# Routing stage of an MoE layer on TensorE: ranks, lists and the first gather between the shared expert's products

## The chip, the core and the metric

The kernel runs on one core of one Trainium2 chip. The metric is the device time of one execution in microseconds (us), from the first to the last work of the core. The kernel before was run three times; its median is 1766.47 us.

## The reference, cut to what matters

Two layers are computed, each a mixing sub-layer and a mixture-of-experts (MoE) sub-layer, for 256 tokens of width 1024. The change touches the MoE sub-layer alone: a router picks 8 of 64 experts for each token (from the best 4 of 8 groups), every expert is a SwiGLU network with hidden width 256, and one shared expert of the same size takes every token.

```python
D_MODEL, SEQ, DEPTH = 1024, 256, 2
N_EXPERTS, TOP_K, EXPERT_HIDDEN, SHARED_HIDDEN = 64, 8, 256, 256
...
def swiglu(h, wg, wu, wd):
    return (jax.nn.silu(h @ wg) * (h @ wu)) @ wd

def moe_ffn(h, w_router, router_bias, we_gate, we_up, we_down, ws_gate, ws_up, ws_down):
    scores = jax.nn.sigmoid((hf @ w_router).astype(jnp.float32))
    choice = scores + router_bias.astype(jnp.float32)
    ...
    _, top_idx = lax.top_k(jnp.where(emask, choice, -jnp.inf), TOP_K)
    top_w = jnp.take_along_axis(scores, top_idx, -1)
    top_w = top_w / jnp.sum(top_w, -1, keepdims=True) * ROUTED_SCALE
    ...
    routed = jax.ops.segment_sum(yb.reshape(P, D), row_tok, num_segments=N + 1)[:N]
    shared = swiglu(hf, ws_gate, ws_up, ws_down)
    return (routed + shared).reshape(B, T, D)
```

All products are in float32, or in float32r where the kernel splits a value in an upper and a lower part.

## The kernel before

Each engine has one program, written out by hand in its own block, and the programs meet through semaphores. TensorE (PE), VectorE (DVE), ScalarE (ACT) and SyncE (SP, which issues the weight transfers) matter here. A loop runs over the two layers; in a layer the mixing sub-layer comes first, then the routing stage, then the experts.

**The routing stage, on PE.** After the output projection and the second norm, PE computes the router's logits into bank 5 (16 products of `hT` with `wrt`) and turns the normed tokens into banks 0 to 3 (16 transposes, `htok_full`). Then come the shared expert's gate product into bank 6 and its up product into bank 7: 16 matmuls of 128x256 each, in two halves of 8 (`f` = 0, 1), in the loop `for i in range(2)` at L1497 to L1503. Each ends with an increment of `mix_used`. Then PE waits for `sel_ready` and computes the ranks of each token within its experts (L1506 to L1510: three products of 64 columns with `sel`, two of one column that count an expert's tokens) into bank 4 (`rank_full`). `keep_busy(5, 12)` at L1521 multiplies the identity by itself 12 times into bank 5. Its results aren't used. After `shared_hidden` and `htok_split` follow the first four of the eight output chunks of the shared down product (8 matmuls of 128x256, into banks 0 and 1), the prefix product (one column, bank 5, waits for `lists_in`), the other four chunks, and the list products (three of 32 columns and one of one column, bank 5, wait for `onehot_ready`, tell `list_full`). Then come four gathers of 8 matmuls (`gather`, L1536, with one-hot columns `G` that pick the tokens of the first four experts from `htokH` and `htokL`) into banks 4, 6, 7 and 4, and the first `step` of the experts' loop.

**The same stage on DVE.** It selects the experts (L1018 to L1051, last `sel_ready`), forms the shared expert's hidden values from ACT's silu of bank 6 (`shs`) and bank 7 (L1055 to L1058, `shared_hidden`), takes the lower parts of the tokens (L1061, four instructions, `htok_split`), then waits for `rank_full` and makes positions (L1065, L1066), the first one-hot columns (L1071, `g_ready`), the flags of experts with more than 64 tokens (L1078, L1079, `lists_in`), after the prefix the list's one-hots (L1084 to L1088, `onehot_ready`), and after `list_full` the list as integers (L1092 to L1094, `list_ready`).

**ACT** makes the silu (L638) once `mix_used` says that gate and up products are done, and later copies each gather from its bank to `xg` (L484, `xg_copied`).

**The experts' loop.** 64 experts are taken two at a time, as 32 pairs. In `step` PE computes gate and up products of a pair into bank 5, turns the one-hot columns, gathers the tokens of the pair after the next, adds the last pair's results into banks 0 to 3 (`scatter`), and computes the pair's down product.

**The transfers.** SP issues every weight as a transfer of 1 MB, in the order of its program; an issue that waits holds back all behind it. A ring of six slots holds the mixing weights and the shared expert's three matrices, and afterwards the first pair of experts; a second ring holds the second pair. The first pair's six transfers wait slot by slot for the last use of the mixing weights there (L380), in the order gate, gate, up, up, down, down:

```python
sp.wait_ge(mix_used, l * N_PE + max(range(s, N_MIX, MIXRING)) - N_MOD + 1)
```

By `place` (L289) the second gate waits for the shared gate product, the second up for the shared up product, and the second down for the shared down product. The second pair's six transfers stand behind that one in SP's queue.

## Time and profile before

| what | us |
|---|---|
| median of 3 runs (lowest, highest) | 1766.47 (1765.55, 1767.27) |
| profiled execution, its own time | 1765.09 |
| its span, first to last instruction | 1763.3 |
| PE busy | 1657.4 (94% of the span) |
| DVE busy | 574.7 (33%) |
| ACT busy | 378.4 (21%) |
| HBM read | 526.07 MB, 299 GB/s over the span |

The mean granted TensorE clock is 0.981 of full speed. A line of the timeline gives the start in us from the span's start, the duration, the engine (PE is a matmul, PEld the weight load that overlaps it, SPq an issue of SP), the line of the kernel, the operation, what it writes and reads, and how many instructions are merged; behind it stands the idle time before it and what ended it. One float32 matmul of the program leaves two records, so that x64 stands for the 32 matmuls of the gate and up product. The end of a matmul is modelled, so that lengths on PE are best taken from one start to the next.

### The profile page before, as it was taken

To read this page: it belongs to the slowest core of one execution; us is meant where nothing else is said; L and a number is where in the kernel's file an instruction comes from. 1 tells how busy PE (TensorE), PEld (TensorE's weight loads), DVE (VectorE), ACT (ScalarE), POOL (GpSimd) and SP (SyncE) were. 2 spreads that over 40 slices of the span, in tenths; PEclk is the share of its full clock that TensorE was granted. 3 is DMA by queue.
4 is the path that set the end of the run, shared out by engine and by line. 5 is a ranking of instruction groups with operands and counts; after the bars stand their busy time and mean duration, and the time that the engine had idled before them with its cause. 6 is when DMAs were issued, how large, how long until landed. Compare 5 with 4: busy or idle time off the path is not lost.

```text
span 1763.3 us, 29178 instructions
## 1 busy us (share of the span) xinstructions
PE 1657.4 (94%) x11931; PEld 1216.8 (69%) x11931; DVE 574.7 (33%) x1104; ACT 378.4 (21%) x711; POOL 19.5 (1%) x26
## 2 busy tenths in 40 slices
PE   3998999999999999999988989999999999999997
PEld 2886988766666666666556868887666666666665
DVE  5583865211111111111124847652111111111113
ACT  2131003122222222222121220031222222222222
POOL 0002000000000000000000020000000000000000
PEclk9998999999999999999999999999999999999998
DMA  9988001899999999995649971017999999999952
GB/s 385 343 289 280 1 1 48 324 417 416 415 396 393 401 382 409 394 393 209 254 143 376 322 253 42 1 48 298 417 417 414 396 388 403 395 399 392 394 235 96
DMA packets 128340, 528.17 MB, mean 300 GB/s; under 512 B 11334, under 2 KB 51084, under 8 KB 86668
## 3 DMA queue, kind: packets, MB, share of 16 engines
q1 hardware_dynamic: 124096, 525.47, 76.1%
q10 hardware_dynamic: 4172, 1.68, 0.4%
q8 instruction: 52, 0.85, 0.2%
q14 instruction: 20, 0.16, 0.0%
HBM read 526.07 MB, written 1.05 MB: 299 GB/s over the span
## 4 chain that ended last, share of the span: by engine, by line
PE 87%; DMA 6%; ACT 3%; DVE 3%; issue 1%; SPq 0%; PEld 0%; PEldq 0%; DVEq 0%
PE bank L1189 86%; DMA ring<-in_w_in 3%; ACT scratch L484 3%; PE bank L1192 2%; DMA scratch<-in_x 1%; DVE scratch L921 1%; DMA ring<-in_we_up 1%; DMA ring<-in_w_ada 1%; DVE rstd L743 0%; DVE scratch L942 0%; DVE scratch L939 0%; DVE scratch L940 0%; DVE hT L769 0%; ACT scratch L494 0%; DVE rstd L741 0%
## 5 line engine op out<-in xcount | busy, mean ns | idle before, releaser
L1189 PE MATMUL bank<-scratch 128*64 128x256 f32 (+6 forms) x4104 | 517.6, 377 | 12.8 <-ACT scratch L484 5.9
L1189 PEld LDWEIGHTS bank<-scratch 128*64 128x64 f32 (+2 forms) x4104 | 340.9, 159 | 175.8 <-issue 80.8
L1189 PE MATMUL bank<-ring,scratch 128*64 128x256 f32 (+1 forms) x2800 | 380.7, 427 | 5.8 <-DMA ring<-in_we_up 4.3
L484 ACT COPY scratch<-bank 128x512 f32<-128x512 f32 (+3 forms) x289 | 160.3, 562 | 954.3 <-PE bank L1189 931.1
L1189 PEld LDWEIGHTS bank<-ring,scratch 128*64 128x64 f32 x2800 | 199.7, 138 | 166.9 <-issue 83.2
L1189 PE MATMUL bank<-hT,ring 128*128 128x256 f32 x1184 | 261.2, 380 | 13.7 <-DMA ring<-in_w_in 13.7
L1189 PEld LDWEIGHTS bank<-hT,ring 128*128 128x128 f32 x1184 | 223.4, 190 | 47.4 <-DMA ring<-in_w_in 17.7
L1110 DVE SCALAR_TENSOR_TENSOR y_lower<-bank,scratch,y_upper 128x512 fp32r<-128x512 f32 x128 | 96.1, 751 | 358.9 <-ACT y_upper L666 358.9
L666 ACT ACTIVATE y_upper<-bank,scratch 128x512 fp32r<-128x512 f32 x128 | 88.1, 688 | 268.0 <-PE bank L1189 268.0
L1100 DVE TENSOR_REDUCE scratch<-bank 64x1 f32<-64x2 f32 x64 | 9.7, 151 | 392.0 <-PE bank L1189 392.0
L1189 PE MATMUL bank<-onehots_turned,y_upper 128*128 128x256 f32 x512 | 126.1, 284 | 3.1 <-DVE y_lower L1110 3.1
L1189 PE MATMUL bank<-onehots,htok_upper 128*128 128x256 f32 x512 | 113.6, 303 | 14.3 <-ACT scratch L484 14.3
L1189 PE MATMUL bank<-onehots_turned,y_lower 128*128 128x256 f32 x512 | 125.3, 282 | 0.0
L1189 PE MATMUL bank<-onehots,htok_lower 128*128 128x256 f32 x512 | 102.9, 282 | 0.0
L1189 PEld LDWEIGHTS bank<-onehots_turned,y_upper 128*128 128x128 f32 x512 | 98.2, 192 | 4.9 <-DVE y_lower L1110 4.9
L1189 PEld LDWEIGHTS bank<-onehots_turned,y_lower 128*128 128x128 f32 x512 | 98.2, 192 | 0.0
L1189 PEld LDWEIGHTS bank<-onehots,htok_upper 128*128 128x128 f32 x512 | 78.2, 190 | 28.6 <-ACT scratch L484 28.5
L809 DVE SCALAR_TENSOR_TENSOR scratch<-ring,small,scratch 128x2048 f32<-128x2048 f32 x28 | 65.7, 2351 | 41.4 <-DMA ring<-in_w_ada 41.4
L1189 PEld LDWEIGHTS bank<-onehots,htok_lower 128*128 128x128 f32 x512 | 78.8, 189 | 0.0
L1192 PE MATMUL bank<-con,scratch 128*128 128x128 f32 x348 | 56.8, 288 | 14.6 <-DMA scratch<-in_x 12.4
L1103 DVE TENSOR_TENSOR scratch<-scratch,bank 128x256 f32<-128x256 f32 x64 | 27.0, 422 | 101.5 <-ACT scratch L656 101.5
L1192 PEld LDWEIGHTS bank<-con,scratch 128*128 128x128 f32 x348 | 42.2, 148 | 19.6 <-DMA scratch<-in_x 12.5
(207 smaller groups left out, 956.1 us busy)
## 6 DMA issues: line engine op xcount, KB each, us to landing
ring<-in_we_gate SPq DMA_DIRECT2D x70, 1024.0 KB, 8.0
ring<-in_we_up SPq DMA_DIRECT2D x70, 1024.0 KB, 11.9
ring<-in_we_down SPq DMA_DIRECT2D x70, 1024.0 KB, 9.4
scratch<-in_we_gate SPq DMA_DIRECT2D x64, 1024.0 KB, 8.7
scratch<-in_we_up SPq DMA_DIRECT2D x64, 1024.0 KB, 12.7
scratch<-in_we_down SPq DMA_DIRECT2D x64, 1024.0 KB, 10.1
ring<-in_w_ada SPq DMA_DIRECT2D x48, 1024.0 KB, 9.9
ring<-in_w_in SPq DMA_DIRECT2D x24, 1024.0 KB, 9.7
```

The costliest lines, as they stand in the source:

```text
L484: nc.scalar.copy(out_, in_).then_inc(S[told], 1)
L666: nc.scalar.activation(yH[:, 512 * half:512 * half + 512], bank[6 + half][:, :], ACT.Copy, scale=wslot[:, 0:1]).then_inc(S["y_hi"], 1)
L809: tell(v.scalar_tensor_tensor(total, w, ccol[:, m // 2:m // 2 + 1], total, ALU.mult, ALU.add), "mod_used")
L921: return v.tensor_tensor(dst[:, 3 * g:3 * g + 3, :], bank[b][:, 0:384].rearrange("p (c t) -> p c t", c=C), mask.unsqueeze(1).to_broadcast( ...
L1100: v.tensor_reduce(wslot[0:64, 0:1], bank[7][0:64, 0:2], AX.X, ALU.add)
L1103: tell(v.tensor_tensor(hid, sg, bank[5][:, 256:512].rearrange("p (f s) -> p f s", f=2), ALU.mult), "hid_ready")
L1110: tell(v.scalar_tensor_tensor(yL[:, cols], bank[6 + half][:, :], wslot[:, 0:1], yH[:, cols].bitcast(F32), ALU.mult, ALU.subtract), "y_lo")
L1189: return nc.tensor.matmul(out_, lhsT, rhs, start=start, stop=stop, **kw)
L1192: return nc.tensor.transpose(out_, in_, K("ident", 0, n)[:, 0:n])
```

## The change

On PE, `gate_up` of the shared expert is cut into four calls of 8 matmuls. The rank products come after the gate product, the prefix product between the halves of the up product, and the list products after it. The 12 filler products of `keep_busy(5, 12)` are gone. The first of the four gathers follows, then the whole shared down product in one piece, then the other three gathers. On DVE the product that makes the shared hidden values moves from its place ahead of the lower parts to one behind `onehot_ready`. SP, ACT and the experts' loop have the same programs as before.

```diff
--- before.py
+++ after.py
@@ -1052,10 +1052,6 @@
                 tell(last, "sel_ready")
                 dve.wait_ge(S["sel_ready"], 1)
 
-                dve.wait_ge(S["shared_silu"], 1)
-                dve.wait_ge(mix_used, l * N_PE + N_PE - 1)
-                tell(v.tensor_tensor(shh.rearrange("p f t -> p (f t)"), shs.rearrange("p f t -> p (f t)"),
-                                     bank[7][:, :], ALU.mult), "shared_hidden")
                 for b in range(4):
                     dve.wait_ge(S["htok_copied"], b + 1)
                     tell(v.tensor_tensor(by_eighth(htokL, b // 2, b % 2), in_eighths(bank[b]),
@@ -1088,6 +1084,10 @@
                     last = v.tensor_scalar(onehot[0:64, b, :], K("iota", 0, 64)[:, 0:32], fidx[0:64, b:b + 1],
                                            flags[0:64, b:b + 1], ALU.is_equal, ALU.mult)
                 tell(last, "onehot_ready")
+                dve.wait_ge(S["shared_silu"], 1)
+                dve.wait_ge(mix_used, l * N_PE + N_PE - 1)
+                tell(v.tensor_tensor(shh.rearrange("p f t -> p (f t)"), shs.rearrange("p f t -> p (f t)"),
+                                     bank[7][:, :], ALU.mult), "shared_hidden")
                 dve.wait_ge(S["list_full"], 1)
                 link(v.tensor_copy(oint[:, :], bank[5][0:1, 0:33]))
                 v.tensor_scalar(oexp[:, :], oint[:, :], 2, None, ALU.logical_shift_right)
@@ -1494,44 +1494,30 @@
                         k, n = b % 2 * 4 + i, b // 2
                         last = turn(bank[b][:, i * P:i * P + P], hT[:, k, n * P:n * P + P])
                     last.then_inc(S["htok_full"], 1)
-                for i in range(2):
+                def shared_gate_up(i, f):
+
                     w = mix_wait(pe, l, "shared", i).rearrange("p (k n) -> p k n", k=DC)
-                    for f in range(2):
-                        for k in range(DC):
-                            last = mm(bank[6 + i][:, f * T:f * T + T], w[:, k, f * P:f * P + P], hT[:, k, :],
-                                      k == 0, k == DC - 1)
-                    last.then_inc(mix_used, 1)
-
+                    for k in range(DC):
+                        last = mm(bank[6 + i][:, f * T:f * T + T], w[:, k, f * P:f * P + P], hT[:, k, :],
+                                  k == 0, k == DC - 1)
+                    return last
+
+                shared_gate_up(0, 0)
+                shared_gate_up(0, 1).then_inc(mix_used, 1)
                 pe.wait_ge(S["sel_ready"], 1)
                 mm(bank[4][:, 0:NEXP], K("incl"), sel[:, 0, :])
                 mm(bank[4][:, NEXP:2 * NEXP], K("ones"), sel[:, 0, :], True, False)
                 mm(bank[4][:, NEXP:2 * NEXP], K("incl"), sel[:, 1, :], False, True)
                 mm(bank[4][0:64, 128:129], sel[:, 0, :], K("ones")[:, 0:1], True, False)
                 mm(bank[4][0:64, 128:129], sel[:, 1, :], K("ones")[:, 0:1], False, True).then_inc(S["rank_full"], 1)
-
-
-                def shared_down(chunks):
-                    for c in chunks:
-                        for f in range(2):
-                            last = mm(bank[c // 2][:, c % 2 * T:c % 2 * T + T], w[:, f, c * P:c * P + P], shh[:, f, :],
-                                      c % 2 == 0 and f == 0, True, skip_group_check=True)
-                    return last
-
-                keep_busy(5, 12)
-                pe.wait_ge(S["shared_hidden"], 1)
-                pe.wait_ge(S["htok_split"], 4)
-                w = mix_wait(pe, l, "shared", 2).rearrange("p (k n) -> p k n", k=2)
-                shared_down(range(4))
+                shared_gate_up(1, 0)
                 pe.wait_ge(S["lists_in"], 1)
                 mm(bank[5][0:64, 0:1], K("strict", 0, 64)[:, 0:64], fsum[0:64, :]).then_inc(S["prefix_full"], 1)
-                shared_down(range(4, DC)).then_inc(mix_used, 1)
+                shared_gate_up(1, 1).then_inc(mix_used, 1)
                 pe.wait_ge(S["onehot_ready"], 1)
                 for b in range(3):
                     mm(bank[5][0:1, 0:32], K("ids", 0, 64)[:, b:b + 1], onehot[0:64, b, :], b == 0, b == 2)
                 mm(bank[5][0:1, 32:33], fsum[0:64, :], K("ones", 0, 64)[:, 0:1]).then_inc(S["list_full"], 1)
-
-
-
 
                 def gather(i, b, bk=4):
 
@@ -1608,8 +1594,17 @@
                         last.then_inc(d_used if half else S["y_first_full"], 1)
 
                 pe.wait_ge(S["htok_copied"], 5)
+                pe.wait_ge(S["htok_split"], 4)
                 pe.wait_ge(S["g_ready"], 1)
-                for i in range(4):
+                gather(0, 0, FIRST_BANKS[0])
+                w = mix_wait(pe, l, "shared", 2).rearrange("p (k n) -> p k n", k=2)
+                pe.wait_ge(S["shared_hidden"], 1)
+                for c in range(DC):
+                    for f in range(2):
+                        last = mm(bank[c // 2][:, c % 2 * T:c % 2 * T + T], w[:, f, c * P:c * P + P], shh[:, f, :],
+                                  c % 2 == 0 and f == 0, True, skip_group_check=True)
+                last.then_inc(mix_used, 1)
+                for i in range(1, 4):
                     if i == 3:
                         pe.wait_ge(S["xg_copied"], 1)
                     gather(i, 0, FIRST_BANKS[i])
```

On PE, in the stage from the shared expert's gate product to the list products (`ring` holds weights, `sel`, `fsum`, `onehot` and `shh` lie in `scratch`), this stands before:

```order
L1189 MATMUL bank<-hT,ring 128x256 x16
L315 REGISTER_ALU
L1189 MATMUL bank<-hT,ring 128x256 x16
L1189 MATMUL bank<-scratch,con 128x64 x3
L1189 MATMUL bank<-con,scratch 64x1 x2
L1189 MATMUL bank<-con 128x128 x12
L1189 MATMUL bank<-scratch,ring 128x256 x8
L1189 MATMUL bank<-scratch,con 64x1
L1189 MATMUL bank<-scratch,ring 128x256 x8
L1189 MATMUL bank<-scratch,con 1x32 x3
L1189 MATMUL bank<-con,scratch 1x1
```

and this in the changed kernel:

```order
L1189 MATMUL bank<-hT,ring 128x256 x16
L1189 MATMUL bank<-scratch,con 128x64 x3
L1189 MATMUL bank<-con,scratch 64x1 x2
L315 REGISTER_ALU
L1189 MATMUL bank<-hT,ring 128x256 x8
L1189 MATMUL bank<-scratch,con 64x1
L1189 MATMUL bank<-hT,ring 128x256 x8
L1189 MATMUL bank<-scratch,con 1x32 x3
L1189 MATMUL bank<-con,scratch 1x1
```

The 12 products of `con` alone are gone, the rank products stand 16 matmuls earlier, the prefix lies inside the up product, and the down product (`scratch,ring`) has left this piece. It comes back one gather later, on the same engine directly behind the last row above:

```order
L1189 MATMUL bank<-onehots,htok_upper 128x256 x2
L1189 MATMUL bank<-onehots,htok_lower 128x256 x2
L1189 MATMUL bank<-onehots,htok_upper 128x256 x2
L1189 MATMUL bank<-onehots,htok_lower 128x256 x2
L1189 MATMUL bank<-scratch,ring 128x256 x16
L1189 MATMUL bank<-onehots,htok_upper 128x256 x2
L1189 MATMUL bank<-onehots,htok_lower 128x256 x2
```

Four rows of 2 are one gather; the other three gathers stand behind the 16 matmuls of the down product. On DVE, behind the last step of the selection (`sel_ready`), this stands before:

```order
L1051 TENSOR_SCALAR scratch<-scratch 128x64 x2
L1056 REGISTER_ALU
L1057 TENSOR_TENSOR scratch<-scratch,bank 128x512
L1061 TENSOR_TENSOR htok_lower<-bank,htok_upper 128x8x64 x4
L1065 TENSOR_TENSOR scratch<-bank,scratch 128x128
```

and in the changed kernel, from the first one-hot columns to the list:

```order
L1067 TENSOR_TENSOR onehots<-con,scratch 128x256 x2
L1074 TENSOR_SCALAR scratch<-con,bank 64x3
L1075 TENSOR_REDUCE scratch<-scratch 64x1
L1077 CAST choice_weights<-scratch 128x128
L1078 TENSOR_TENSOR choice_weights<-scratch,choice_weights 128x128
L1080 COPY scratch<-bank 64x1
L1082 TENSOR_TENSOR scratch<-scratch 64x1 x2
L1084 TENSOR_SCALAR scratch<-con,scratch 64x32 x3
L1088 REGISTER_ALU
L1089 TENSOR_TENSOR scratch<-scratch,bank 128x512
L1092 CAST oint<-bank 1x33
```

The product of 128x512 that tells `shared_hidden` (L1057 before, L1089 now) stood behind the selection and stands now ahead of the list; nothing else changes its order on DVE.

## Rows read from the trace of the kernel before

**Rows 1.** Chain of work that ended last, by line, whole span
```profile
PE bank L1189 86%; DMA ring<-in_w_in 3%; ACT scratch L484 3%; PE bank L1192 2%; DMA scratch<-in_x 1%; DVE scratch L921 1%; DMA ring<-in_we_up 1%; DMA ring<-in_w_ada 1%; DVE rstd L743 0%; DVE scratch L942 0%; DVE scratch L939 0%; DVE scratch L940 0%; DVE hT L769 0%; ACT scratch L494 0%; DVE rstd L741 0%
```

**Rows 2.** Chain in order of time, experts' loop: start, us, what
```profile
371.37 15.23 PE bank L1189 x116
...
387.26 15.23 PE bank L1189 x116
```

**Rows 3.** PE's waits, 290 to 800 us: total, times, longest
```profile
PE bank L1189 <- ACT scratch L484: 7.7, 30, 0.8
```

**Rows 4.** Timeline, layer 1, routing stage, PE
```profile
301.49 13.98 PE L1189 MATMUL bank<-hT,ring 128*128 128x256 f32 x64
...
315.30 0.78 PE L1189 MATMUL bank<-scratch,con 128*128 128x64 f32 x6
...
316.33 2.94 PE L1189 MATMUL bank<-con 128*128 128x128 f32 x24
...
319.44 3.32 PEld L1189 LDWEIGHTS bank<-scratch,ring 128*128 128x128 f32 x16 [0.36 <-issue]
...
323.10 0.27 PE L1189 MATMUL bank<-scratch,con 64*64 64x1 f32 x2
...
326.95 0.34 PE L1189 MATMUL bank<-scratch,con 64*1 64x32 f32 x6
...
327.24 0.50 PE L1189 MATMUL bank<-onehots,htok_upper 128*128 128x256 f32 x2
...
332.10 7.13 PE L1189 MATMUL bank<-ring,scratch 128*64 128x256 f32 x64 [0.76 <-ACT scratch L484]
```

**Rows 5.** Timeline, layer 1, routing stage, DVE and ACT
```profile
307.75 0.42 DVE L1051 TENSOR_SCALAR scratch<-scratch 128x64 f32<-128x64 f32 x2
...
315.50 0.60 ACT L638 ACTIVATE scratch<-bank 128x512 f32<-128x512 f32 x1 [11.29 <-PE bank L1189]
...
316.29 0.69 DVE L1057 TENSOR_TENSOR scratch<-scratch,bank 128x512 f32<-128x512 f32 x1 [8.12 <-ACT scratch L638]
...
316.89 2.48 DVE L1061 TENSOR_TENSOR htok_lower<-bank,htok_upper 128x512 fp32r<-128x512 f32 x4
...
320.80 0.15 DVE L1079 TENSOR_REDUCE scratch<-scratch 64x1 f32<-64x3 f32 x1
...
323.96 0.71 DVE L1088 TENSOR_SCALAR scratch<-con,scratch 64x32 f32<-64x32 f32 x3
...
328.50 0.59 ACT L484 COPY scratch<-bank 128x512 f32<-128x512 f32 x1 [12.40 <-PE bank L1189]
...
331.38 0.59 ACT L484 COPY scratch<-bank 128x512 f32<-128x512 f32 x1 [0.37 <-PE bank L1189]
```

**Rows 6.** Timeline, layer 2, same stage, PE and DVE
```profile
1185.79 13.98 PE L1189 MATMUL bank<-hT,ring 128*128 128x256 f32 x64
...
1192.04 0.42 DVE L1051 TENSOR_SCALAR scratch<-scratch 128x64 f32<-128x64 f32 x2
...
1216.40 7.13 PE L1189 MATMUL bank<-ring,scratch 128*64 128x256 f32 x64 [0.77 <-ACT scratch L484]
```

**Rows 7.** Timeline, layer 1, SP's queue (time from first to last issue)
```profile
316.00 11.43 SPq L388 DMA_DIRECT2D ring<-in_we_down  x2
...
328.61 0.92 SPq L388 DMA_DIRECT2D scratch<-in_we_up  x2
```

**Rows 8.** Transfers issued 325 to 345 us: KB each, median us to landing
```profile
scratch<-in_we_up SPq DMA_DIRECT2D x2, 1024.0 KB, 13.1
```

**Rows 9.** Timeline, start of the second pair's gate and up product
```profile
346.13 7.08 PE L1189 MATMUL bank<-scratch 128*64 128x256 f32 x64
```

**Rows 10.** Stretches: us, busy per engine (count), granted clock, DMA share, GB/s
```profile
370.00:384.00 14.00, 13.76 (x108) 9.09 (x109) 1.93 (x4) 2.88 (x6) 0.00 (x0) 1.00 1.02 417
...
847.00:852.00 5.00, 5.00 (x32) 2.77 (x29) 0.00 (x0) 0.34 (x1) 0.00 (x0) 0.70 0.10 39
```

**Rows 11.** Timeline, PE behind the wait of 2.63 us in layer 1's last part
```profile
845.94 5.66 PE L1189 MATMUL bank<-ring,scratch 128*64 128x256 f32 x32 [2.63 <-DMA ring<-in_we_up]
```

## The prediction

> **What bounds the kernel now.** I read the chain of waits first, since it tells on which engine time counts. 86% of the span lies on PE's helper line, 3% on ACT's copies that PE waits for, and no line of a transfer has more than 3% [rows 1]. Then I read the chain in order of time inside the experts' loop: it repeats every 387.26 - 371.37 = 15.89 us, which is one pair of experts, with PE at work for 15.23 us of it [rows 2]. The table of PE's waits from 290 to 800 us has three rows; the greatest is ACT's copy of a gather, 7.7 us in 30 waits, none longer than 0.8 us, and no transfer is in it [rows 3]. So PE alone sets the pace from the routing stage to the end of the experts, and each us that PE saves ahead of the loop should come off the end, in both layers.
>
> The timeline of PE then gives the stage itself [rows 4]. The shared expert's gate and up products start at 301.49, the rank products at 315.30, the fillers at 316.33. The down product's weight load starts at 319.44, the prefix at 323.10, the list products at 326.95, the first gather at 327.24, the first pair of experts at 332.10. From start to pair that is 30.61 us. Layer 2 has 1216.40 - 1185.79 = 30.61 us too [rows 6], so one working serves for both. In these 30.61 us PE does nothing that a later stage needs from 316.33 to 319.44: it multiplies the identity and then waits until DVE has made the hidden values and the lower parts.
>
> **The sum, part by part.** All times are of layer 1.
>
> *The cut of the gate and up products.* 32 matmuls take 315.30 - 301.49 = 13.81 us, so 8 take 3.45 us [rows 4]. The gate product then ends at 301.49 + 6.90 = 308.39.
>
> *The ranks in the middle.* They need the selection, whose last step starts at 307.75 and takes 0.42 us, so it is there at 308.17 [rows 5], 0.2 us ahead of PE. In layer 2 it is 1192.46 against 1185.79 + 6.90 = 1192.69 [rows 6], also in time. I cost this wait at nothing; what covers it is the second half of the gate product, and if the cover were gone by x us, PE would stand for x with the up product queued behind. The ranks take 316.33 - 315.30 = 1.03 us as before [rows 4] and end at 309.42. The first half of the up product ends at 312.87.
>
> *The prefix.* It needs `lists_in`. On DVE the lower parts no longer stand behind the hidden values, so they start at the end of the selection, 308.2. From their start to the end of the flags' sum it was 320.95 - 316.89 = 4.06 us [rows 5]; that gives 312.26, and the ranks that it reads are ready at 309.4, before the lower parts are done. So PE finds it 0.6 us early. The prefix alone takes 326.95 - 319.44 = 7.51 less two halves of the down product of 323.10 - 319.44 = 3.66 each, that is 0.19 us [rows 4]. PE goes on at 313.06 and ends the up product at 316.51.
>
> *The list products.* `onehot_ready` came 324.67 - 323.10 = 1.57 us after the prefix began [rows 4, 5]; now at 312.87 + 1.57 = 314.4, 2 us early. They take 327.24 - 326.95 = 0.29 us [rows 4] and end at 316.80.
>
> *The first gather.* It needs one-hot columns and lower parts, done by 312. Four gathers are copied from 328.50 to 331.38, so one takes 0.96 us [rows 5], and PE is through at 317.76. Its result lies in bank 4, which DVE has read for the last time by 312.3.
>
> *The new wait.* The down product needs the hidden values, which need the whole up product: ACT's silu started 315.50 - 315.30 = 0.20 us after PE's next instruction, DVE's product 0.79 us after the silu, for 0.69 us [rows 4, 5], and PE went on 319.44 - 319.37 = 0.07 us after DVE's last result [rows 4, 5]. From 316.51 this makes 318.26, so PE stands for 0.50 us. The DVE instruction with this result is now queued behind `onehot_ready`, which is no hindrance at 314.4; behind it on DVE stand the list as integers and the second one-hot columns, wanted by PE only at the first pair, 11 us later.
>
> *The down product and the rest.* 2 x 3.66 = 7.32 us give 325.58. The other three gathers: the first copy starts 328.50 - 327.24 = 1.26 us after the first gather, two more follow at 0.96, and PE begins the pair 332.10 - 331.38 = 0.72 us after the last copy starts [rows 4, 5]. 325.58 + 1.26 + 1.92 + 0.72 = 329.48.
>
> So the first pair starts at 329.48 in place of 332.10, **2.6 us earlier in each layer**. The difference says the same: 3.11 us of fillers and waiting go, 0.50 us of waiting comes. Both layers give 5.2 us. The profiled execution took 1765.09 us (span 1763.3) and would take 1759.9. It stood 1.4 us below the median of the runs, 1766.47, and against the median the forecast is **1761.3 us**.
>
> *The transfers.* SP's program is the same, but the slots come free at other times. The up slot comes free at 316.51 in place of 315.30, 1.2 us later. Its weights are wanted in the second half of the first pair's gate and up product, after 329.48 + 3.5 = 333.0, which leaves more than 16 us; even with the 13.1 us that an up took with others ahead of it [rows 8] that is enough. The second down (the later of the two issues that lie 11.43 us apart from 316.00 [rows 7]) and all of the second pair behind it wait for the shared down product, which ends at 325.58 in place of 326.95. So they leave 1.4 us earlier, while PE wants them 2.6 us earlier. Their margin shrinks by 1.2 us. How large is it? The second pair's ups leave from 328.61 to 329.53 [rows 7] and land 13.1 us later in the median [rows 8], at 342.6. PE's product for this pair starts at 346.13 and comes to the ups at half its 7.08 us [rows 9], 349.7. A margin of 7 us falls to nearly 6. Later pairs have no smaller one so long as transfers outrun PE: in the loop 417 GB/s are moved at most [rows 10], at which a pair of 6.29 MB takes 15.1 us against PE's 15.89.
>
> The transfers are also where a rule would make something else of the sum. By the Trainium skill, "DMA: Bandwidth & Descriptors", section "Where 436 GB/s comes from", a transfer from HBM is bound by a core's share of about 358 GB/s; by it the change would be worth the earlier issue alone. Here the trace disagrees, with 417 GB/s in a stretch of 14 us.
>
> *What no row prices.* A wait that is already fulfilled, set between two matmuls of a stream (there are four more such places), shows as no gap between the up product and the ranks at 315.30. The nearest visible gap without a releaser is 0.36 us of the weight load at 319.44 [rows 4]. I take nothing, since the row at 315.30 is the same situation; the other end would be 4 x 0.36 = 1.4 us a layer. In the other direction, the 0.50 us of new waiting could vanish if ACT and DVE answer faster, 1.0 us in all: 1760.3.
>
> **Rivals.** *The transfers pace the loop once PE starts sooner.* For it: the transfer engines' busy share reads 1.02 in the loop [rows 10], so they never rest. Against it: not one of PE's waits there is for a transfer [rows 3], and the margin is near 6 us. If it held, the end would move only with the issue of the second pair, 1.4 us a layer: 1766.47 - 2.7 = 1763.7 us, no difference that counts.
>
> *The clock falls at the down product: slower than before.* The fillers may be what keeps PE's clock at its upper level of 2.4 GHz across the stage. Without them PE comes to a wait, at 317.76, and the 16 matmuls behind it are the place where a lower clock would be paid. The price: where the granted clock was 0.70 in a stretch, with its lower level of 1.2 GHz in part of it [rows 10], 32 records took 5.66 us [rows 11] that take 7.13 / 2 = 3.57 us at full clock [rows 4], 1.59 times as long. On 7.32 us that costs 4.3 us and leaves 1.7 us of loss a layer: 1769.9 us, and with a factor of 2 it would be 1775.9. It decides against the change once more than 2.61 / 0.59 = 4.4 us of work run low. A drop for half as long would make it no difference. Against it: in the experts' loop PE meets waits of up to 0.8 us [rows 3] and the granted clock is 1.00 [rows 10], while the low stretch lies behind a wait of 2.63 us [rows 11]. The new wait is 0.50 us and the fillers' place is taken by products of the same size. By the Trainium skill, "TensorE: Matmul & The Clock Gate", section "A second HAM failure mode: psum-queue depth-cycling", frequent short pauses between groups of matmuls can bring the clock down too; the trace disagrees so far, with 1.00 in a stretch of the loop.
>
> *The routing answers late.* Selection and flags have 0.2 and 0.6 us to spare. Should DVE be 1 us later in both places, PE would lose 0.8 us a layer and the time would be 1762.9. This is the upper edge of the forecast's own case, and bank reads beside matmuls could do it; all DVE durations used here were measured beside matmuls, though.
>
> **How the numbers follow.** About 0.2% (3.5 us) is what a measurement of this kernel can tell from no change; faster means below 1762.9. The forecast's case has 80 in 100, all of it faster. The transfers' case has 9, and a short drop of the clock 6: together 15 for no difference. The long drop has 5, slower. The likeliest is 1761.3 us. The range starts at 1759.3, a us under the 1760.3 of the vanished wait for the scatter of a median (before, it spans 1.7 us), and goes to 1764.1, which takes in the late routing, the four unpriced waits and the transfers' 1763.7; the rest of the short drop and the long one are left out.
>
> **What would show it.** In the profile of the changed kernel, right is: ranks about 6.9 us after the start of the gate product with no wait ahead, no wait ahead of the prefix, about 0.5 us of PE waiting for DVE ahead of the down product, the first pair 28.0 us after the start of the gate product in place of 30.6, the loop still at 15.89 us a pair with no wait for a transfer, and a granted clock of 1.00 throughout the stage. It is wrong if PE waits for the selection or the flags, if the first pairs wait for gate or up weights, if the stretch of the down product shows a clock below 1.00, or if a pair takes longer than before.

## The result and the profile after

| | kernel before | changed kernel |
|---|---|---|
| median of 20 runs each, us | 1765.43 (1759.77 to 1769.60) | 1755.56 (1749.78 to 1765.86) |
| ratio, 95% interval | | 0.9944 (0.9932 to 0.9957) |
| profiled execution, us (span) | 1765.09 (1763.3) | 1750.58 (1748.8) |
| mean granted TensorE clock, profiled execution | 0.981 | 0.987 |

The change is worth 9.9 us, with an interval from 7.6 to 12.0 us, and the forecast was 5.2 us. The direction was right, but the time lies below the range. Runs of one kernel spread over 10 to 16 us here, much more than the three runs that were known beforehand.

The stage itself, in the timeline of PE in layer 1 of the changed kernel, answers to [rows 4]:

```profile
297.26 2.11 PE L1189 MATMUL bank<-hT,ring 128*128 128x256 f32 x9
...
304.17 0.78 PE L1189 MATMUL bank<-scratch,con 128*128 128x64 f32 x6
...
305.20 3.72 PE L1189 MATMUL bank<-hT,ring 128*128 128x256 f32 x16
...
308.85 0.27 PE L1189 MATMUL bank<-scratch,con 64*64 64x1 f32 x2
309.06 3.72 PE L1189 MATMUL bank<-hT,ring 128*128 128x256 f32 x16
...
312.71 0.34 PE L1189 MATMUL bank<-scratch,con 64*1 64x32 f32 x6
...
313.00 0.50 PE L1189 MATMUL bank<-onehots,htok_upper 128*128 128x256 f32 x2
...
314.37 7.14 PE L1189 MATMUL bank<-scratch,ring 128*128 128x256 f32 x32 [0.15 <-DVE scratch L1089]
...
321.16 0.59 PE L1189 MATMUL bank<-onehots,htok_upper 128*128 128x256 f32 x2
...
325.14 7.13 PE L1189 MATMUL bank<-ring,scratch 128*64 128x256 f32 x64 [0.76 <-ACT scratch L484]
```

The stage takes 325.14 - 297.26 = 27.88 us, and 27.87 in layer 2, in place of 30.61. The only wait in it, apart from the one ahead of the pair, is 0.15 us for DVE ahead of the down product. DVE and ACT stand as the forecast had them (timeline of the same stretch, beside [rows 5]):

```profile
303.52 0.42 DVE L1051 TENSOR_SCALAR scratch<-scratch 128x64 f32<-128x64 f32 x2
303.97 2.48 DVE L1057 TENSOR_TENSOR htok_lower<-bank,htok_upper 128x512 fp32r<-128x512 f32 x4
...
307.89 0.15 DVE L1075 TENSOR_REDUCE scratch<-scratch 64x1 f32<-64x3 f32 x1
...
309.72 0.71 DVE L1084 TENSOR_SCALAR scratch<-con,scratch 64x32 f32<-64x32 f32 x3
...
312.81 0.60 ACT L638 ACTIVATE scratch<-bank 128x512 f32<-128x512 f32 x1 [12.83 <-PE bank L1189]
...
313.53 0.69 DVE L1089 TENSOR_TENSOR scratch<-scratch,bank 128x512 f32<-128x512 f32 x1 [3.10 <-ACT scratch L638]
```

The selection ends at 303.94, 0.23 us ahead of the ranks; the flags' sum at 308.04, 0.8 us ahead of the prefix. PE's waits from 280 to 800 us, the table of [rows 3] with its three rows, still know no transfer:

```profile
PE bank L1189 <- ACT scratch L484: 7.9, 31, 0.8
PE bank L1189 <- ACT hT L508: 0.8, 1, 0.8
PE bank L1189 <- DVE scratch L1089: 0.2, 1, 0.2
```

In SP's queue, beside [rows 7], the second down left after the down product, at 321.5, and the second pair's ups from 323.11; the ups landed 13.1 us after their issue as before, at 337.2 in the median:

```profile
313.31 8.62 SPq L388 DMA_DIRECT2D ring<-in_we_down  x2
...
323.11 1.02 SPq L388 DMA_DIRECT2D scratch<-in_we_up  x2
```

```profile
scratch<-in_we_up SPq DMA_DIRECT2D x2, 1024.0 KB, 13.1
```

PE starts the second pair's product at 339.17 and comes to its ups 3.5 us later, at 342.7. The margin is 5.5 us, where the forecast had nearly 6. The loop's stretches are as before too (370 to 384 us, granted clock 1.00, 419 GB/s):

```profile
370.00:384.00 14.00, 13.76 (x114) 9.88 (x112) 2.91 (x7) 3.25 (x7) 0.00 (x0) 1.00 1.02 419
```

So the stage gives 2.73 us a layer, 5.47 in all. To see where the rest of the 14.5 us between the two profiled spans lies, I cut both traces at the same instructions (the second norm of a layer, the gate product, the first pair, PE's return from its wait for the listed expert's weights behind the loop, the norm at the layer's end). These are differences of starts, in us:

```
stretch                                     before    changed   difference
start to second norm, layer 1               292.88    288.68     -4.20
norm to gate product                          8.61      8.58     -0.03
stage, layer 1                               30.61     27.88     -2.73
experts' loop to the listed expert          513.84    512.60     -1.24
listed experts, layer end                    70.42     68.42     -2.00
next layer's mixing part                    260.82    260.28     -0.54
norm to gate product                          8.61      8.59     -0.02
stage, layer 2                               30.61     27.87     -2.74
experts' loop to the listed expert          512.65    512.40     -0.25
listed experts to the last norm              23.26     22.49     -0.77
last norm to the end                         10.99     11.01     +0.02
```

The first 4.20 us lie ahead of anything the change could touch, so they are chance of the two executions: there the kernel before had more of the low clock (a mean granted clock of 0.95 against 0.98). What lies behind the first stage is small and scattered. The two profiles alone can't say whether any of it belongs to the change; the experiments had to.

### The profile page after: what moved, and what is told of

The parts are those of the page before. It is cut to its first block, busy times and chain, and to the rows that moved or that the text cites. A ratio compares the mean times of both kernels' runs of the same rounds, so it can differ in the third digit from the quotient of the medians.

```text
span 1748.8 us, 29082 instructions
## 1 busy us (share of the span) xinstructions
PE 1644.5 (94%) x11883; PEld 1206.8 (69%) x11883; DVE 574.4 (33%) x1104; ACT 377.8 (22%) x711; POOL 19.5 (1%) x26
## 4 chain that ended last, share of the span: by engine, by line
PE 87%; DMA 5%; ACT 3%; DVE 3%; issue 1%; SPq 0%; PEld 0%; PEldq 0%; DVEq 0%
PE bank L1189 86%; DMA ring<-in_w_in 3%; ACT scratch L484 3%; PE bank L1192 2%; DMA scratch<-in_x 1%; DVE scratch L921 1%; DMA ring<-in_we_up 1%; DMA ring<-in_w_ada 1%; DVE rstd L743 0%; DVE scratch L942 0%; DVE scratch L939 0%; DVE scratch L940 0%; DVE hT L769 0%; ACT scratch L494 0%; DVE rstd L741 0%
## 6 DMA issues: line engine op xcount, KB each, us to landing
scratch<-in_we_down SPq DMA_DIRECT2D x64, 1024.0 KB, 10.3
```

## The experiments

Each kernel ran in five rounds beside the kernel before. The list of runs gives a mean granted clock for each. Two theories stood first: **A**, only work and waits of the stage left the path, and the rest is chance; **B**, the change also alters how long the clock is low, by the fillers (B1), by the length of the stage (B2) or by the new order (B3).

**1. The changed kernel again**

> The changed kernel again, beside the kernel before on one chip. The stage from the second norm to the first pair lost 2.76 us a layer between the two profiles, 5.5 in all, while the median fell by 9.9. Theory A (only the stage's work and waits left the path; the rest is where the clock happened to be low in the sampled runs): 5.5 us below the kernel before, and against the low-clock share of each run both kernels lie on lines that are 5.5 us apart. Theory B (the fillers or the new length of the stage also change how often the clock is low elsewhere or in the stage): about 10 us below.

Measured: 1755.99 us (8 runs), ratio 0.9947 (0.9925 to 0.9969), 9.4 us below the kernel before. The upper end of this interval, 5.5 us, touches A. The first comparison's interval, which begins at 7.6 us, leaves A out.

**2. The fillers taken out of the kernel before**

```diff
-                keep_busy(5, 12)
```

> The kernel before without its 12 filler products; PE waits for the hidden values and the lower parts in their place. Theory A (the fillers cover a wait that is there anyway, 3.1 us until the last lower part): same time within 1 us. Theory B1 (the fillers themselves bring the clock down in a share of the runs): about 4 us faster. Opposite theory (the fillers hold the clock up): slower, by up to 4.3 us a layer, with the granted clock below 1.00 at the down product.

Measured: 1766.59 us, ratio 1.0010 (0.9990 to 1.0029). B1 falls: the fillers don't hurt. In the stage they do what a filler is for, as the timeline of PE in layer 1 and the granted clock of a stretch (the field behind the engines) show:

```profile
316.01 5.38 PE L1189 MATMUL bank<-scratch,ring 128*128 128x256 f32 x16 [3.07 <-issue]
```

```profile
317.50:320.50 3.00, 3.00 (x9) 2.37 (x8) 0.41 (x2) 0.00 (x0) 0.00 (x0) 0.50 0.44 178
```

Behind a wait of 3.07 us the clock falls to 1.2 GHz inside the down product, whose first half takes 5.3 us in place of 3.66, and the stage is 32.30 us in both layers instead of 30.61. That is the forecast's rival of the falling clock, in the kernel where it does occur. The 3.4 us of both layers don't show in the whole time: it rose by 1.8 us, and the interval takes in no change. In the changed kernel the wait is 0.15 us, and the stretch of the down product has the full clock:

```profile
313.00:317.00 4.00, 3.85 (x24) 3.39 (x21) 1.79 (x6) 1.00 (x2) 0.00 (x0) 1.00 0.74 271
```

**3. Twice the fillers in the kernel before**

```diff
-                keep_busy(5, 12)
+                keep_busy(5, 24)
```

> The kernel before with 24 fillers in place of 12: they end 2.7 us later, of which 0.3 us lay in the wait, so the stage is longer by 2.3 to 2.6 us a layer. Theory A: 4.7 to 5.2 us slower. Theory B2 (the length of the stage shifts all that follows against something periodic, and so changes the clock's losses later): anything from 0 to 10 us slower, not in step with the work added.

Measured: 1769.92 us, ratio 1.0021 (1.0003 to 1.0040); the stage is 32.85 us. 2.24 us more a layer cost 3.7 us by the ratio, 5.1 by the medians. A fits here; B2 allowed 0 to 10 us and isn't tested by it.

**4. Fillers in the changed kernel: 14, then 17, 8, 22 and 11**

```diff
+                keep_busy(0, 14)
                 pe.wait_ge(S["shared_hidden"], 1)
                 for c in range(DC):
```

> The changed kernel with 14 filler products (3.1 us) behind the first gather, ahead of the wait for the hidden values. The stage is as long as before the change again. Theory A: 5.2 us slower than the changed kernel, that is like the kernel before within 1 us. Theory B1 (the fillers hurt the clock): 10 us slower than the changed kernel. Theory B3 (the excess comes from the new order itself, not from the length or the fillers): 5.2 us slower than the changed kernel and 4 to 5 us faster than the kernel before.

Measured: 1767.66 us, stage 30.62 us. It is 11.7 us above the repeated changed kernel for 5.5 us of work, and level with the kernel before (ratio 1.0006). B1 had 10 us for this run, but it fell in part 2. B3 falls, since the new order with the old length has no advantage. Left were the length, and chance; a further theory, C, the place of the code that follows, came up with part 5.

> The changed kernel with 17 fillers behind the first gather (14 gave 1767.7 us): the stage is 3.40 us a layer longer than changed, 6.8 us in all, and 0.66 us a layer longer than with 14. Theory A (time goes with the work added, what is left is chance of the sample): 1.3 us above the kernel with 14 fillers, near 1768.5 us. Theory B2 (the length of the stage decides how later waits of TensorE meet the clock's changes, so the time of low clock elsewhere is not monotone in the length): the low-clock share is back near that of the changed kernel (0.983 to 0.984 mean granted clock in place of 0.980) and the time is 1755.7 + 6.8 = 1762.5 us, below that with 14 fillers though more is added.

Measured: 1762.60 us, stage 31.28 us. With 0.67 us a layer more work than with 14 fillers the kernel is 5.1 us faster, as B2 had it and against A.

> The changed kernel with 8 fillers there: the stage is 1.42 us a layer longer than changed, 2.8 us in all. Theory A: 1755.7 + 2.8 = 1758.5 us. Theory B2: the low-clock share may be that of the changed kernel or of 14 fillers, so between 1758.5 and 1763 us, with the mean granted clock telling which.

Measured: 1763.51 us (mean 1762.8), stage 29.27 us, 0.5 us above what B2 allowed and 5 us above A.

> The changed kernel with 22 fillers there: 4.5 us a layer longer than changed, 9.0 us in all. Theory A, counted from the changed kernel: 1764.7 us; counted from 14 fillers: 1771.2 us. Theory B2: between 1764.7 and 1769 us, by the mean granted clock.

Measured: 1763.61 us (mean 1765.0), stage 32.40 us, 1.1 us below the lower figure of both theories and 7.6 us below A's count from 14 fillers.

> The changed kernel with 11 fillers: the stage comes to 29.95 us a layer, 2.07 us longer than changed, between those with 8 (29.28) and 14 (30.62). Theory A, counted from the changed kernel: 1755.8 + 4.1 = 1759.9 us. Theory B2: the remainder (mean time less twice the stage) was 1704.3 us with 8 fillers and 1706.0 with 14, against 1700.0 of the changed kernel, so here near 1705 and the time near 1764.9 us. Theory D, that the samples differ by chance: either.

Measured: 1763.78 us, mean 1763.2, stage 29.94 us. B2 said 1764.9 and A 1759.9; the mean's own uncertainty is 0.9 us. It lies on B2's side.

**5. The same lengths in the old order**

```diff
-                keep_busy(5, 12)
+                keep_busy(5, 17)
```

> The kernel before with 17 fillers in place of 12. Its stage comes to 31.3 us a layer, the length of the changed kernel with 17 fillers, in the old order of instructions; 0.7 us a layer longer than the kernel before. Theory A: 1.4 us slower than the kernel before. Theory B2 (the length of the stage decides, not its order or its code): like the changed kernel with 17 fillers, 1762.6 to 1763.1 us, that is 1 to 2 us faster than the kernel before although it does more. Theory C (the place of the code that follows decides, since each variant shifts it): no relation to either.

Measured: 1761.92 us, ratio 0.9985 (0.9965 to 1.0005), stage 31.30 us. It lies within 0.7 us of the changed kernel with 17 fillers and 3.0 us below the kernel before, although PE has 0.69 us a layer more to do. A's 1.4 us more lie outside the interval, which ends 0.9 us above the kernel before; that the kernel with more work is faster isn't shown by it, since the interval takes in 1.

> The kernel before with 22 fillers: the stage comes to 32.41 us a layer, as in the changed kernel with 22. Theory A, counted from the kernel before: 1764.9 + 3.6 = 1768.5 us. Theory B2: the remainder of the changed kernel with 22 fillers, 1700.2 us, and so a mean near 1765 us, 4 us below the kernel with 24 fillers (1768.9) of which only 0.9 us is work.

Measured: 1767.75 us, mean 1767.1 with an uncertainty of 1.5, stage 32.41 us. This lies between B2's 1765 and A's 1768.5 and tells nothing apart. The step of 4 us that B2 expected between 22 and 24 fillers isn't shown.

**6. Empty instructions in place of fillers**

```diff
                 shared_gate_up(0, 1).then_inc(mix_used, 1)
+                for _ in range(28):
+                    pe.nop()
```

> The changed kernel with 28 empty instructions on PE behind the gate product, as many as 14 fillers have, which PE's queue should take while the product runs: the same length of the stage, code moved as far as with 14 fillers. Theory B2: as the changed kernel, 1755.5 to 1756 us. Theory C: 1760 us or more, with the losses of the kernel with 14 fillers (1767.7 us less its 5.5 us of work, so near 1762).

Measured: 1756.30 us, stage 27.87 us. The trace has as many instructions as that of the changed kernel (29082). Another sign says that the empty ones did not move the code: a certain block of PE's instructions, fetched from memory by a packet of its own (more on it below), came 9.6 us after the issue of the listed expert's gate weights, as in the changed kernel (9.5), and 14 fillers had moved it to 1.5 us. So I count the run as one more repetition and doesn't test theory C. Nor do the pairs of part 5, which have as many fillers as each other and so their later code in nearly the same place.

**7. Parts of the change undone, and one step more**

The first gather back behind the down product (`for i in range(4)`, and no `gather(0, ...)` ahead):

> The changed kernel with the first gather back behind the down product, one part undone. PE then stands from the list products to the hidden values, 1.35 us, and one gather of 0.96 us comes behind the down product: the stage is 0.96 us a layer longer than changed, near 28.84 us, 1.9 us in all. Theory A: 1757.6 us. Theory B2: 1757.6 us plus up to 4 us, by the mean granted clock. A third view, that the early gather is worth nothing since its time was hidden: no difference to the changed kernel.

Measured: 1757.93 us, 0.3 us from A, stage 28.84 us, and in the table of PE's waits this row:

```profile
PE bank L1189 <- DVE scratch L1089: 1.3, 1, 1.3
```

The prefix behind the whole up product:

```diff
                 shared_gate_up(1, 0)
+                shared_gate_up(1, 1).then_inc(mix_used, 1)
                 pe.wait_ge(S["lists_in"], 1)
...
-                shared_gate_up(1, 1).then_inc(mix_used, 1)
```

> The changed kernel with the prefix product behind both halves of the up product, one part undone. The list products then wait for DVE (1.6 us from the prefix) with nothing between: the stage is longer by about 1.0 us a layer, near 28.9 us (0.2 us less for the cut of the up product that goes, 1.4 us of waiting, less 0.2 us of the wait ahead of the down product). Theory A: 1757.6 us. Theory B2: 1757.6 plus up to 4 us. A view that the prefix's place is worth nothing: 27.9 us of stage.

Measured: 1761.20 us, 3.6 us above A and inside B2's range, stage 28.72 us, with this row:

```profile
PE bank L1189 <- DVE scratch L1084: 1.4, 1, 1.4
```

In the stage the early gather is worth 0.96 us a layer, as expected, and the early prefix 0.84 in place of 1.0. The two kernels' stages are 0.1 us apart and their times 3.3 us by the medians, 2.1 +-1.8 us by the means. All four gathers ahead of the down product:

```diff
-                w = mix_wait(pe, l, "shared", 2).rearrange("p (k n) -> p k n", k=2)
-                pe.wait_ge(S["shared_hidden"], 1)
-                for c in range(DC):
...
-                last.then_inc(mix_used, 1)
                 for i in range(1, 4):
-                    if i == 3:
-                        pe.wait_ge(S["xg_copied"], 1)
+                    pe.wait_ge(*((S["shared_silu"], 1), (S["shared_hidden"], 1), (S["xg_copied"], 1))[i - 1])
                     gather(i, 0, FIRST_BANKS[i])
+                w = mix_wait(pe, l, "shared", 2).rearrange("p (k n) -> p k n", k=2)
+                for c in range(DC):
...
+                last.then_inc(mix_used, 1)
```

> The change carried one step on: all four gathers ahead of the shared down product, the second waiting for the silu of bank 6, the third for the hidden values of bank 7, so that ACT's copies run beside the down product and the wait of 0.76 us ahead of the first pair goes, as does the 0.15 us ahead of the down product. Theory A: the stage falls from 27.88 to 26.9 us a layer, the time to 1753.8 us. Theory B2: the stage as in A, the time 1753.8 us plus up to 4 us. Rival: the first pair's second down and the second pair's weights, issued 3 us later against the work, come late and PE waits for a transfer in the first or second pair: 1755 us or more with such a wait in its table.

Measured: 1757.12 us, stage 26.67 us, 1.21 us shorter than changed. No wait for a transfer appeared, and the waits of 0.76 us went; these are its rows of PE's waits from 280 to 810 us:

```profile
PE bank L1189 <- ACT scratch L484: 7.1, 30, 0.2
PE bank L1189 <- ACT hT L508: 0.8, 1, 0.8
```

And yet the time isn't below the changed kernel's; it was forecast at 1753.8 us by A, and up to 4 us more by B2. No experiment found a faster kernel than the changed one.

**The table that decides.** All runs of each kernel (of the kernel before those of the four later comparisons): the stage from the traces, the mean time and its uncertainty, the remainder (mean less twice the stage), and the low-clock time, which is the mean over the runs of the time multiplied by one less the granted clock. The three comparisons of the change as it is, the empty instructions' among them, stand together. The kernel before had means of 1764.2 to 1765.6 us in its five comparisons, so runs of different comparisons can be set side by side to about 1 us.

```
kernel                    runs  stage   mean          remainder  low-clock time
all gathers first           12  26.67   1757.4 +-0.9   1704.1     33.7
changed (3 comparisons)     38  27.88   1755.9 +-0.6   1700.2     30.1
prefix late                 12  28.72   1760.6 +-1.1   1703.2     33.6
first gather late           12  28.84   1758.5 +-1.4   1700.8     33.3
changed, 8 fillers          12  29.27   1762.8 +-0.8   1704.3     34.4
changed, 11 fillers         12  29.94   1763.2 +-0.9   1703.3     32.5
before (12 fillers)        122  30.61   1765.1 +-0.3   1703.8     34.5
changed, 14 fillers         12  30.62   1767.2 +-0.9   1706.0     36.4
changed, 17 fillers         12  31.28   1763.1 +-1.0   1700.6     32.5
before, 17 fillers          12  31.30   1762.4 +-1.4   1699.8     28.8
before, no fillers          12  32.30   1766.8 +-1.1   1702.2     37.3
changed, 22 fillers         12  32.40   1765.0 +-1.2   1700.2     31.5
before, 22 fillers          12  32.41   1767.1 +-1.5   1702.3     34.0
before, 24 fillers          12  32.85   1768.9 +-1.0   1703.2     32.9
```

Were A true, the remainder would be one number. It is 1700.2 +-0.6 for the changed kernel and 1703.8 +-0.3 for the kernel before, 1700.2 +-0.8 for the two kernels at 31.3 us together, and 1704.5 +-0.5 for the changed kernel with 8, 11 and 14 fillers together. So the remainder is not one number: it differs by 4 us and more between kernels, up and down along the table. The groups were formed with the numbers known. At nearly equal length the two orders agree at 31.3 us (1700.6 +-1.0 and 1699.8 +-1.4) and, within 2 us, at 32.4 us, and are 2.2 +-1.0 us apart at 30.6 us. Length and the place of the later code are not separated by these pairs, because each has equal or nearly equal numbers of fillers (12 and 14, 17 and 17, 22 and 22). The place of the code can't be all of it: the kernels without any filler have 1704.1 +-0.9, 1700.2 +-0.6, 1703.2 +-1.1, 1700.8 +-1.4 and 1702.2 +-1.1 us.

**What the remainder is made of.** Over all runs, with a constant of its own for each kernel, the time rises by 0.67 us for each us of low-clock time. Between before and changed the low-clock time differs by 4.4 us, so that is 3.0 us. At equal low-clock time the two are thus 6.2 us apart, where A had said 5.5. In the traces the low clock never stands in the stage (but for the kernel without fillers); it stands behind PE's long waits elsewhere. These are stretches of the second layer's mixing part with 14 fillers, the weight waits at its start and a later wait:

```profile
935.00:960.00 25.00, 21.09 (x83) 17.41 (x82) 11.72 (x5) 1.66 (x3) 0.00 (x0) 0.86 1.01 356
1040.00:1065.00 25.00, 20.11 (x189) 14.15 (x178) 9.26 (x15) 4.67 (x9) 3.17 (x3) 0.80 1.01 336
```

and the like with 17 fillers, where the first has the full clock and the second less of the low one:

```profile
925.00:950.00 25.00, 19.46 (x88) 16.17 (x87) 10.37 (x5) 1.66 (x3) 0.00 (x0) 1.00 1.05 372
1040.00:1065.00 25.00, 20.10 (x169) 16.38 (x170) 15.42 (x32) 7.17 (x11) 0.00 (x0) 0.93 0.65 207
```

These are single traces. With 22 fillers and 32.4 us of stage, layer 2's mixing part took 265.0 us in the new order and 260.4 us in the old one, so the length alone doesn't set it in one execution.

The second piece is in the wait for the weights of the first listed expert, behind the loop. It has the same transfers in each kernel; with 14 fillers, issued from 838 us, gate and up landed in the second and third of these rows; the first, of the transfers' table from 838 to 844 us, is one packet of a queue that fetches instructions.

```profile
q8 instruction: 1, 0.02, 1.2%
ring<-in_we_gate SPq DMA_DIRECT2D x1, 1024.0 KB, 6.1
ring<-in_we_up SPq DMA_DIRECT2D x1, 1024.0 KB, 8.1
```

With 17 fillers the table of the same stretch (832 to 838 us) has no such packet, and they landed in

```profile
ring<-in_we_gate SPq DMA_DIRECT2D x1, 1024.0 KB, 4.8
ring<-in_we_up SPq DMA_DIRECT2D x1, 1024.0 KB, 6.9
```

The stretch from the first pair to PE's return takes 513.7 to 514.8 us in both layers of the kernels with 8, 11 and 14 fillers and in layer 1 of the kernel before, and 512.3 to 512.8 us in the other 25 of the 32 layers that were profiled.

All 16 traces show what goes with it. Queue q8 carries 52 packets of 16 KB in each kernel; in most places some 110 to 150 matmul records of PE lie between one and the next, so I take them for PE's own program. In layer 1 of the kernels without fillers such a packet comes 7.4 to 9.6 us after the issue of the gate weights, with 17 to 24 fillers 5.4 to 7.3 us ahead of it, and with 8, 11, 12 and 14 fillers between 0.3 us ahead and 1.5 us after it. Over both layers a packet falls from 0.3 us ahead to 2.3 us after the issue in eight layers, those of the kernels with 8, 11, 12 and 14 fillers. In seven of them the up weights landed 7.9 to 9.4 us after their issue, and these are the seven long stretches; in the eighth (layer 2 of the kernel before, where the packet of 1.1 us began 0.15 us ahead of the issue) and in the other 24 layers it was 6.7 to 7.0 us. So this piece goes with the place of the code, theory C, and not with the length: 28.84 and 32.30 us of stage without fillers are free of it. With the first gather late, a packet 7.4 us after the issue met the down weights in layer 1, and they landed after 10.3 us, not the 8.9 us of its layer 2. That the packet delays the weights is a reading from the coincidence in time; no run moved the packet alone.

Between the one trace of the kernel before and the three of the changed one this is 1.5 us. With the stage's 5.5 the three make 10.0 us, where the means differ by 9.2 and the first comparison by 9.9. The kernels with 14 and 17 fillers add up the same way: 1.3 us more of work, 2.7 us less in the two long stretches (513.85 and 514.01 us against 512.65 and 512.50) and 0.67 x 3.9 = 2.6 us less for the clock make 4.0 us less, where the means differ by 4.1.

## Why the prediction missed

**Right.** PE alone paced the stage and the loop, and no transfer came late. The selection came 0.23 us early (forecast 0.2), the flags 0.8 (0.6). The stage was forecast at 27.99 us and took 27.88. The sum hid two errors of opposite sign. Each of the two new cuts in PE's stream costs 0.2 us (8 matmuls of the up product take 3.65 us, not 3.45; with the prefix behind it the whole up product takes 7.10 us, not 7.30), where "I take nothing" was the choice; and the down product in one piece takes 321.16 - 314.37 = 6.79 us, not 7.32, since its own cut is gone. From the end of the list products to the down product it was 1.37 us against 1.46.

**Wrong.** The step that failed is in the first part: "each us that PE saves ahead of the loop should come off the end, in both layers". It priced the change at the stage's 5.2 us and took the other 1700 us as fixed. They aren't. The change moved the work and the instructions behind the stage, and with them the remainder fell from 1703.8 to 1700.2 us: 3.0 us by less time at the low clock, 1.5 us in the landing of one transfer, which in the kernel before met a fetch of PE's instructions in layer 1. So some 4 us of the gain came from the other 1700 us, a term that the prediction put at nothing. They don't come with each shortening, as the kernel with all gathers ahead shows: 1757.4 for 1755.9 us, where 2.4 us of gain were due. In the same way "the range starts at 1759.3" came from a scatter of 1.7 us in three runs, while 122 runs of the kernel before scatter with a standard deviation of 3.2 us.

**The rivals.** The transfers' rival had no case, also where the second pair's loads left 3.7 us later against the first pair than in the changed kernel (all gathers first). The clock's rival was right about the fillers and wrong about the change: the low clock came with a wait of 3.07 us and not with 0.15 us. The granted clock read 1.00 through the stage in the changed kernel, with its pauses of 0.15 and 0.76 us, and from 280 to 800 us as a whole, with 31 pauses of up to 0.8 us behind ACT's copies. By the Trainium skill, "TensorE: Matmul & The Clock Gate", section "A second HAM failure mode: psum-queue depth-cycling", frequent short pauses between groups of matmuls can bring the clock down; with pauses as long and as frequent as these it did not happen here.

**Open.** Shown is that the remainder differs between kernels by 4 us, that low-clock time is part of it, and that the long landings of the listed expert's weights coincide with PE's instruction fetches. Not shown is what sets the low-clock time: length of the stage and place of the code changed together wherever fillers were added, and the order was varied at three lengths only. That the length acts by shifting the later waits against the moments at which the clock changes is my reading of the two facts that low-clock time and remainder move together and that its stretches lie behind long waits; no run isolates it. Among single traces chance is as large as the effect, as the 4.20 us ahead of the stage show. The kernel with 22 fillers in the old order fits neither theory well. No run moved the code without adding work.

## What to carry to other kernels

Work that waits for a chain on other engines is best filled with real products, and each new cut in the up product's stream cost 0.2 us here, so few and large pieces are best. In a kernel with several long TensorE waits, don't price a shift of all later work at its own length alone: add a few us either way (here 4), and test a gain of this size with fillers of several lengths before it is put down to the idea. Three runs don't give the scatter of a kernel; the mean granted clock of each run tells how much of a difference goes with the clock. Where a weight transfer that TensorE waits for lands late in one kernel and not in another, look in the transfers' table for a packet of an instruction queue beside it.

## What the runs showed of the hardware

A kernel with more work can be faster. With 17 fillers in place of 14 the changed kernel fell from 1767.7 to 1762.6 us (means 1767.2 +-0.9 and 1763.1 +-1.0). With 17 in place of 12 the kernel before went from 1764.9 to 1761.9 us, with an interval that takes in no change. Where a 16 KB packet of instructions began within 0.3 us ahead to 2.3 us after the issue of a gate transfer, the up transfer of 1 MB behind it landed in 7.9 to 9.4 us in seven layers of eight, and in 6.7 to 7.0 us in the 24 layers without one. Twelve products of 128x128 between two uses of PE saved 1.7 us a layer (30.61 against 32.30 us of stage), since behind 3.07 us of waiting the granted clock was 0.50 and the next 8 products took 5.3 us.
